# Moving the S5 coefficient arithmetic to GpSimd, one layer earlier

## The diff under test

GpSimd computes the angles while the mLSTM layer runs and the powers, the coefficients and the base tables during the feed-forward block after it. ScalarE's Exp and Sin go into that block between its second and third step, and so does a reciprocal on VectorE. The loads of B and C are issued after the first piece of layer norm 7 in place of its last. VectorE clears two buffers, scr(9) and scr(3), so that the two sets of B tiles don't share one; the C tiles come first. The first rotation table is made in half of scr(7), from the time at which the first unit of u is projected; table 1 waits for the transposes of the first B tiles, whose buffer it takes.

```diff
-            return (high if n in HG_LN + GLU_LN else hT_r), low
+            if n == S5_TURN:
+                return scr_r(4).rearrange("p (j t) -> p j t", j=KT), low
+            return (high if n in HG_LN + GLU_LN else hT_r), low
...
 def glu_steps_of(eng, g, one, beside=None):
     for s in range(2):
         one(eng, g, s)
+    if beside:
+        beside(eng)
     with eng.Fori(0, g.loops) as i:
...
 # ml_act, after the exponential of ml_D
+    act.wait_ge(sem("s5_steps"), 1)
+    a.activation(s5["dt"], s5["dt"], ACT.Exp).then_inc(sem("s5_acts"), 1)
+    act.wait_ge(sem("s5_acts"), done("s5_acts"))
 # ml_pool
+    g.dma_start(s5_ldt[:, :], W["s5_log_dt_2"][0].partition_broadcast(P))...
...
+    s5_angles_pool(pool)         # last in ml_pool
...
+def s5_turns_act(act):           # beside glu_act of the mLSTM layer
+    act.wait_ge(sem("s5_steps"), 2)
+    a.activation(s5["mag"], s5["tmp"], ACT.Exp)...
+    a.activation(s5["sin"], s5["r"], ACT.Sin)...
+    a.activation(s5["half"], s5["r"], ACT.Sin, scale=0.5).then_inc(sem("s5_acts"), 1)
+def s5_den_dve(dve):             # beside glu_dve of the mLSTM layer
+    ...                          # parity of ident, two reductions
+    v.reciprocal(s5["den"], s5["den"]).then_inc(sem("s5_den"), 1)
+def s5_angles_pool(pool):        # den, th, n, r, tmp: tensor_tensor and tensor_scalar on 128x32
+    ...
+def s5_coefs_pool(pool):         # s5_pow by seven squarings, then cr, ci, car, cai
+    pool.wait_ge(sem("s5_acts"), 2)
+    ...
+    s5_base_pool(pool)           # base tables, now in hT_
...
 def s5_pool(pool):
-    pool.wait_ge(sem("ln_done"), LN_PARTS * S5_TURN)
+    pool.wait_ge(sem("ln_done"), LN_PARTS * (S5_TURN - 1) + 1)
     ...                          # loads of B and C
-    pool.wait_ge(sem("s5_pow"), 1)
-    ...                          # base tables
     for q in range(KT):
-        if q >= 2:
+        if q == 0:
+            pool.wait_ge(psum_ready, job("s5", "u", 0))
+        if q == 1:
+            pool.wait_ge(psum_ready, job("s5", "bTa", 3))
+        if q >= 3:
             pool.wait_ge(sem("s5_x"), q - 1)
-        tab, tiles = s5_tab[q % 2], slice(QT * q, QT * (q + 1))
+        tab, tiles = s5_tables(q), slice(QT * q, QT * (q + 1))
...
 def s5_dve(dve):
     for i in range(2):
         unit_low(dve, plan["s5_in"] + i)
-    ...                          # all of the coefficient steps,
-    ...                          # with unit_low of units 2 and 3 after s5_pow
+    dve.wait_ge(sem("s5_pow"), 2)
+    v.memset(scr(9), 0.0)...
     v.memset(scr(3), 0.0)...
+    unit_low(dve, plan["s5_in"] + 2)
     dve.wait_ge(sem("s5_landed"), 16 * 4)
-    b_tiles(car, cai)
     ...                          # C tiles
-    dve.wait_ge(psum_ready, job("s5", "bTa", 3))
-    b_tiles(cr, ci)
+    unit_low(dve, plan["s5_in"] + 3)
+    b_tiles(s5_bst_a, car, cai)
+    b_tiles(s5_bst, cr, ci)
```

More of the change, by code:

```diff
@@ L669, in glu_dve_step, with glu_steps_of @@
             dve.tensor_tensor(lo, hid, hi, ALU.subtract).then_inc(sem("glu_hid_done"), 1)
-        def glu_steps_of(eng, g, one):
+        def glu_steps_of(eng, g, one, beside=None):
             for s in range(2):
                 one(eng, g, s)
+            if beside:
+                beside(eng)
             with eng.Fori(0, g.loops) as i:
@@ L688, in glu_ahead_dve, with glu_act, glu_dve @@
             glu_low(dve, g, "up", 0)
[L690 to L694, removed]
+        def glu_act(act, g, beside=None):
+            glu_steps_of(act, g, glu_act_step, beside)
+        def glu_dve(dve, g, beside=None):
+            glu_steps_of(dve, g, glu_dve_step, beside)
         def wait_glu(g):
@@ L2779, in build @@
         s5_u, s5_BT, s5_CT, s5_y = scr(0), m16(scr(1)), m16(scr(2)), scr(3)
-        s5_bst = scr(3).rearrange("p (r j g c) -> p r j g c", r=2, j=S5_TILES, g=2)
+        s5_bst, s5_bst_a = (scr(n).rearrange("p (r j g c) -> p r j g c", r=2, j=S5_TILES, g=2) for n in (3, 9))
         s5_braw = scr(6, 1024).rearrange("p (r j c) -> p r j c", r=2, c=S5_C)
@@ L2792, in two_quads, with s5_tables @@
             return [quad(scr(b, UNIT // 2, i * (UNIT // 2))) for i in range(2)]
-        s5_tab, s5_w, s5_g = two_quads(4), two_quads(6), two_quads(7)
+        s5_tab, s5_w, s5_g = two_quads(9), two_quads(6), two_quads(7)
+        def s5_tables(q):
+            return s5_g[1] if q == 0 else s5_tab[q % 2]
         s5_BT_a, s5_CT_a = m16(scr(8)), m16(scr(5))
@@ L2800, in build @@
         names = ("dt", "mag", "th", "n", "r", "sin", "half", "den", "cr", "ci", "tmp", "nr")
-        s5 = {k: small[:, 288 + 32 * i:320 + 32 * i] for i, k in enumerate(names)}
-        s5_parity = small[:, 700:702]
+        s5 = {k: small[:, 336 + 32 * i:368 + 32 * i] for i, k in enumerate(names)}
+        s5_parity = small[:, 282:284]
         s5_pow = sb("s5_pow", [P, 2, 8, S5_TILES])
         s5_ldt = small[:, 704:704 + S5_G]
-        s5_pt = scr(9, 512).rearrange("p (r a t) -> p r a t", r=2, a=QT)
+        s5_pt = hT_[:, 0, 512:1024].rearrange("p (r a t) -> p r a t", r=2, a=QT)
         S5_DOUBLED = 4
         S5_BASE = 1 << S5_DOUBLED
-        s5_base_pt = scr(9, 512).rearrange("p (r a t) -> p r a t", r=2, a=S5_TILES)
-        s5_base = scr(9, 1024, 1024).rearrange("p (r a t) -> p r a t", r=2, a=S5_TILES)
+        s5_base_pt = hT_[:, 0, 512:1024].rearrange("p (r a t) -> p r a t", r=2, a=S5_TILES)
+        s5_base = hT_[:, 0, 1024:2048].rearrange("p (r a t) -> p r a t", r=2, a=S5_TILES)
         def declare_s5():
             t = tiles_of("u", 4, "act")
-            for name in ("bTa", "cT", "bT"):
+            for name in ("cT", "bTa", "bT"):
                 t += tiles_of(name, 4, "act")
@@ L2828, in s5_pe @@
             project_channels(pe, "s5", "u", 4, base, hT_parts(S5_TURN), turned(S5_TURN))
-            b16 = scr(3).rearrange("p (m n) -> p m n", n=P)
-            c16 = scr(5).rearrange("p (m n) -> p m n", n=P)
-            for k, (name, src) in enumerate((("bTa", b16), ("cT", c16), ("bT", b16))):
+            b16, a16, c16 = (scr(n).rearrange("p (m n) -> p m n", n=P) for n in (3, 9, 5))
+            for k, (name, src) in enumerate((("cT", c16), ("bTa", a16), ("bT", b16))):
                 pe.wait_ge(sem("s5_bcT"), k + 1)
@@ L2912, in s5_act @@
                     unit_high(act, plan["s5_in"] + 2 + i)
-            for name, dst in (("bTa", s5_BT_a), ("cT", s5_CT), ("bT", s5_BT)):
+            for name, dst in (("cT", s5_CT), ("bTa", s5_BT_a), ("bT", s5_BT)):
                 for i in range(4):
@@ L2940, in s5_act @@
                 act.wait_ge(act_took, act_reads.next())
+        def s5_turns_act(act):
+            a = act
+            act.wait_ge(sem("s5_steps"), 2)
+            a.activation(s5["mag"], s5["tmp"], ACT.Exp).then_inc(act_step, 1)
+            act.wait_ge(act_step, act_steps.next())
+            a.activation(s5["sin"], s5["r"], ACT.Sin).then_inc(act_step, 1)
+            act.wait_ge(act_step, act_steps.next())
+            a.activation(s5["half"], s5["r"], ACT.Sin, scale=0.5).then_inc(sem("s5_acts"), 1)
+            act.wait_ge(sem("s5_acts"), done("s5_acts"))
@@ new lines, in s5_den_dve @@
+        def s5_den_dve(dve):
+            v = dve
+            ev = ident[:, :].rearrange("p (a b c) -> p a b c", b=2, c=S5_C)
+            for b in range(2):
+                v.tensor_reduce(s5_parity[:, b:b + 1], ev[:, :, b, :], AX.XY, ALU.add).then_inc(dve_step, 1)
+                dve.wait_ge(dve_step, dve_steps.next())
+            dve.wait_ge(sem("s5_steps"), 2)
+            v.reciprocal(s5["den"], s5["den"]).then_inc(sem("s5_den"), 1)
+            dve.wait_ge(sem("s5_den"), done("s5_den"))
@@ new lines, in s5_angles_pool @@
+        def s5_angles_pool(pool):
+            g = pool
+            dt, th_, n_, r_, tmp, den = (s5[k] for k in ("dt", "th", "n", "r", "tmp", "den"))
+            pool.wait_ge(sem("s5_ldt_landed"), 16)
+            l2 = s5_ldt[:, :].rearrange("p (j g) -> p j g", g=2)
+            g.tensor_copy(dt[0:64, :], l2[0:64, :, 0]).then_inc(pool_step, 1)
+            pool.wait_ge(pool_step, pool_steps.next())
+            g.tensor_copy(dt[64:P, :], l2[64:P, :, 1]).then_inc(sem("s5_steps"), 1)
+            pool.wait_ge(sem("s5_steps"), done("s5_steps"))
+            g.tensor_tensor(den, s5_are, s5_are, ALU.mult).then_inc(pool_step, 1)
+            pool.wait_ge(pool_step, pool_steps.next())
+            g.tensor_tensor(tmp, s5_aim, s5_aim, ALU.mult).then_inc(pool_step, 1)
+            pool.wait_ge(pool_step, pool_steps.next())
+            g.tensor_tensor(den, den, tmp, ALU.add).then_inc(pool_step, 1)
+            pool.wait_ge(pool_step, pool_steps.next())
+            pool.wait_ge(sem("s5_acts"), 1)
+            g.tensor_tensor(th_, s5_aim, dt, ALU.mult).then_inc(pool_step, 1)
+            pool.wait_ge(pool_step, pool_steps.next())
+            g.tensor_scalar(n_, th_, 1.0 / (2 * math.pi), None, ALU.mult).then_inc(pool_step, 1)
+            pool.wait_ge(pool_step, pool_steps.next())
```

(201 more changed lines are left out.)

39 lines of the change are left out of this document (2 added, 37 removed).

## What the kernel has to compute

```python
def _s5_mixer(x, w_in, a_re, a_im, log_dt, b_re, b_im, c_re, c_im, d_skip, w_out):
    u = x @ w_in
    dt = jnp.exp(log_dt)[:, None]                  # 64 groups
    mag = jnp.exp(a_re * dt)                       # 64 groups x 64 states
    abar_re = mag * jnp.cos(a_im * dt)
    abar_im = mag * jnp.sin(a_im * dt)
    den = a_re * a_re + a_im * a_im
    coef_re = ((abar_re - 1) * a_re + abar_im * a_im) / den
    coef_im = (abar_im * a_re - (abar_re - 1) * a_im) / den
    bbar_re = coef_re[..., None] * b_re - coef_im[..., None] * b_im
    bbar_im = coef_re[..., None] * b_im + coef_im[..., None] * b_re
    ...  # h[t] = abar * h[t-1] + bbar u[t] (complex), y = Re(c h)
    y = jax.nn.gelu(y + d_skip * u)
    za, zb = jnp.split(y @ w_out, 2, axis=-1)
    return za * jax.nn.sigmoid(zb)

for i in range(DEPTH_2):                           # mixers: hgrn, mlstm, s5, hgrn
    x = _layernorm(ALPHA_2 * x + mixer_i(x), ln_g[i, 0], ln_b[i, 0])
    x = _layernorm(ALPHA_2 * x + _swiglu(x, ...), ln_g[i, 1], ln_b[i, 1])
```

## The kernel as it stood

| what | value |
|---|---|
| time, median of 3 runs | 3031.07 us (3029.19 to 3031.32) |
| profiled execution, its own time | 3036.98 us |
| span of its trace | 3035.4 us |
| PE, DVE, ACT, POOL busy | 93%, 51%, 30%, 7% of the span |
| granted TensorE clock, mean | 0.967 of full speed |
| mLSTM's feed-forward block, 2040 to 2080 us | PE busy 40.00 of 40.00 us |
| start of the S5 layer, 2198 to 2222 us | PE busy 17.97, DVE 17.87 of 24.00 us |
| S5, 2222 to 2242 us | PE 9.91, DVE 18.44, POOL 17.91 of 20.00 us |
| S5 loop, 2265 to 2371 us | PE 90.49, DVE 100.33, POOL 62.16 of 106.00 us |

### One profiled run, no edit

How to read it: one execution, slowest core, us unless ns; L and a number is a source line. 1 busy time by engine, 2 the same in 40 slices (tenths; PEclk the granted TensorE clock), 3 DMA queues, 4 the chain that set the end, 5 groups by cost and what they waited for, 6 DMA issues and landing times.

```text
span 3035.4 us, 41561 instructions
## 1 busy us (share of the span) xinstructions
PE 2816.0 (93%) x16726; PEld 2081.6 (69%) x16728; DVE 1557.3 (51%) x2133; ACT 911.9 (30%) x1020; POOL 214.0 (7%) x309
## 2 busy tenths in 40 slices
PE   8888999999899999998898999999969999999998
PEld 8787444444685444443797888888756878898887
DVE  7865211111673111111677656676589575576754
ACT  4523111110441101100533444444320344353442
POOL 2000000000000000000021000000066000012000
PEclk9998999999999999999999999999978999999999
DMA  9204799999636999999533554345520345542550
GB/s 316 99 1 167 324 422 422 422 422 417 214 126 265 422 422 422 422 422 400 188 111 110 181 192 150 120 160 189 180 70 1 102 161 183 165 141 82 167 182 26
DMA packets 274118, 681.86 MB, mean 225 GB/s; under 512 B 10984, under 2 KB 207856, under 8 KB 223296
## 3 DMA queue, kind: packets, MB, share of 16 engines
q1 hardware_dynamic: 266080, 639.79, 56.7%
q0 software_dynamic: 7904, 40.19, 3.7%
HBM read 678.88 MB, written 1.05 MB: 224 GB/s over the span
## 4 chain that ended last, share of the span: by engine, by line
PE 63%; DMA 18%; DVE 15%; issue 2%; ACT 1%; SPq 0%; POOL 0%; DVEq 0%; ACTq 0%; POOLq 0%
DMA ring<-moe_w 17%; PE psum L571 11%; PE psum L1684 8%; PE psum L334 7%; PE psum L587 7%; PE psum L318 6%; PE psum L572 5%; PE psum L348 5%; PE psum L1709 3%; PE psum L1667 1%; PE psum L2272 1%; DVE scratch L3181 1%; DVE ring_r L286 1%; DVE scratch L847 1%; DVE h L503 1%
## 5 line engine op out<-in xcount | busy, mean ns | idle before, releaser
L571 PE MATMUL psum<-scratch_r,scratch_r 128*128 128x512 f32 x1408 | 499.1, 399 | 1.7 <-DVE scratch_r L431 1.6
L1684 PE MATMUL psum<-ring,scratch 128*64 128x512 f32 x2016 | 450.2, 595 | 42.7 <-DMA ring<-moe_w 42.7
L572 PE MATMUL psum<-scratch_r,ring_r 128*128 128x256 f32 x1408 | 395.3, 281 | 0.0
L1684 PEld LDWEIGHTS psum<-ring,scratch 128*64 128x64 f32 x2016 | 146.6, 137 | 320.3 <-issue 316.3
L571 PEld LDWEIGHTS psum<-scratch_r,scratch_r 128*128 128x128 f32 x1408 | 264.5, 188 | 70.3 <-DVE scratch_r L431 5.0
L627 DVE TENSOR_TENSOR ring_r<-ring,scratch_r 128x2048 fp32r<-128x2048 f32 x132 | 294.8, 2285 | 19.4 <-ACT scratch_r L620 19.2
L1883 DVE SCALAR_TENSOR_TENSOR hT_r<-psum,small,hT_r 128x512 fp32r<-128x512 f32 x66 | 46.5, 746 | 453.5 <-ACT hT_r L1822 453.5
L572 PEld LDWEIGHTS psum<-scratch_r,ring_r 128*128 128x128 f32 x1408 | 265.9, 189 | 1.4
L620 ACT CAST scratch_r<-ring 128x2048 fp32r<-128x2048 f32 x132 | 247.1, 1913 | 60.6 <-PE psum L587 60.4
L286 DVE TENSOR_TENSOR ring_r<-ring,scratch_r 128x2048 fp32r<-128x2048 f32 x88 | 203.2, 2321 | 102.2 <-ACT scratch_r L281 100.9
L587 PE MATMUL psum<-scratch_r 128*128 128x512 f32 x704 | 218.9, 392 | 2.4 <-DVE scratch_r L669 2.4
(11 more groups left out here) (522 smaller groups left out, 4192.9 us busy)
## 6 DMA issues: line engine op xcount, KB each, us to landing
ring<-moe_w SPq DMA_DIRECT2D x372, 1024.0 KB, 20.4
ring<-ffn_w_gate_up SPq DMA_DIRECT2D x88, 1024.0 KB, 5.1
ring<-ffn_w_down SPq DMA_DIRECT2D x44, 1024.0 KB, 4.8
ring<-hgrn_w_in SPq DMA_DIRECT2D x32, 1024.0 KB, 5.6
scratch<-moe_w POOLq DMA_DIRECT2D x24, 1024.0 KB, 11.2
ring<-a_w_in SPq DMA_DIRECT2D x16, 1024.0 KB, 13.1
ring<-mlstm_w_in SPq DMA_DIRECT2D x12, 1024.0 KB, 5.3
ring<-kv_w SPq DMA_DIRECT2D x8, 1024.0 KB, 12.1
```

Source lines behind the costliest of these rows:

```text
L571: pe.matmul(bank, w[0][:, j, fc], both[:, :, j, :], start=(j == 0), stop=False)
L572: mm = pe.matmul(bank[:, 0:T], w[1][:, j, fc], both[:, 0, j, :], start=False, stop=(j == KT - 1))
L1684: mm = pe.matmul(psum[c, k, :], xg[:, j, c], ws[x][:, i, k, :], start=(j == 0), stop=(j == KT - 1))
```

## A guess before measuring

VectorE was taken to set the pace from layer norm 7 to the scan loop; 20.9 - 1.8 - 3.0 + 1.75 + 1.5 gave about 19.4 us saved, with 1 us allowed for hosted work: 3012.7 us, range 3008 to 3019.

## Timing with the edit

The edit saved 0.66% of the run time.

| kernel | median of its runs | beside it |
|---|---|---|
| before | 3030.87 us (3029.19 to 3031.32, 4 runs) | |
| changed | 3011.40 us (3010.82 to 3012.55, 4 runs) | ratio 0.9934, 95% interval 0.9919 to 0.9948 |

What follows compares the result with a forecast made beforehand.

Steps and rivals of the forecast that it cites:

- coefficient steps leave: Between layer norm 7 and the scan loop: two coefficient stretches, 14.7 and 6.2 us, together 20.9 us, leave VectorE's path.
- second clearing: On VectorE before the scan loop: one more buffer clearing is added, 1.8 us.
- waits for the casts: VectorE before the loop: third low part starts some 1.5 us after the clearings, fourth waits about as long; 3.0 us.
- wait for the transposes: VectorE before the loop: the 1.75 us wait for the first transposes goes, as the B tiles get two buffers.
- GpSimd less in the way: Before the loop: GpSimd's base tables no longer run beside the first tiles; 1.5 us gained in the sum.
- the tables stay ahead: Before the scan loop: table 0 needs some 15 us from 2208.5 and the loop starts near 2242.
- The strongest way to a slower time: Feed-forward block: late GpSimd angles stall ScalarE, starving TensorE some 27 us, giving about 3039 us; slower 0.03.
- The 1 us that was allowed for the hosted work: Feed-forward block: moved activations, table loads and reciprocal fit idle halves, GpSimd barely slows subtractions; 1 us allowed for all.
- The loop kept its length: Scan loop after the tiles: the prediction said the loop itself keeps its length.

## Looking back

### Why the prediction was right

The prediction was 3012.7 us, faster, with a range of 3008 to 3019; measured were 3011.4 us, from 3030.87. Its mechanism held; that the stage came within 1 us of the sum is in part luck, as three terms missed by about 1 us each and partly cancel.

**The cause: VectorE's coefficient steps were on the path, and left it.** The prediction said that VectorE paces the layer from norm 7 to the scan loop and that two stretches of coefficient steps, 14.7 and 6.2 us, leave it. With those steps put back on VectorE, the low parts of the third and fourth unit of weights among them as before and the rest of the change kept, the kernel took 3030.10 us against 3034.08 for the kernel before on the same chip (ratio 0.9995, interval 0.9984 to 1.0006), and the way from the first two low parts (VectorE's subtractions that split a unit of weights for TensorE) to the scan loop was 54.3 us again (before 54.6, changed 34.2). The rearrangement of buffers and tiles without the move gains nothing that shows.

**The terms of the sum.** From the traces before and after, along that way; the casts are ScalarE's high parts, for which the third and fourth low part wait:

| term | predicted, us | measured, us | read as |
|---|---|---|---|
| coefficient steps leave | -20.9 | -20.9 | rows of the trace before; none is left after |
| second clearing | +1.8 | +2.6 | two take 4.40 (2207.26 to 2211.66), one took 1.80 |
| waits for the casts | +3.0 | +2.0 | 0.79 and 1.19 |
| wait for the transposes | -1.75 | -1.75 | gone |
| GpSimd less in the way | -1.5 | -2.7 | B tiles 15.1 to 13.1, last products of the C tiles 8.4 to 7.6 |
| all | -19.4 | -20.3 | 54.6 to 34.2 (0.5 in small terms) |

The rows behind the fourth and fifth term are, in the kernel before, the starts of the first B tiles, of the second B tiles and of the last products, and in the changed kernel GpSimd's first and last step on table 0 and its first on table 1, with one of VectorE's products between:

```profile
2233.85 0.80 DVE L3103 TENSOR_TENSOR scratch<-scratch,small 128x512 f32<-128x512 f32 x1
...
2245.28 0.81 DVE L3103 TENSOR_TENSOR scratch<-scratch,small 128x512 f32<-128x512 f32 x1 [1.75 <-PE psum L2837]
...
2252.73 1.64 DVE L3134 TENSOR_TENSOR scratch<-scratch,small 128x1024 f32<-128x1024 f32 x1
```

```profile
2209.28 0.54 POOL L3105 COPY scratch<-hT 128x64 f32<-128x64 f32 x2 [11.23 <-PE psum L318]
...
2223.54 1.07 POOL L3074 TENSOR_TENSOR scratch<-scratch,hT 128x256 f32<-128x256 f32 x1
...
2225.19 0.69 DVE L3144 TENSOR_TENSOR scratch<-scratch,small 128x512 f32<-128x512 f32 x1
...
2230.99 1.50 POOL L3105 COPY scratch<-hT 128x64 f32<-128x64 f32 x2 [6.38 <-PE psum L2848]
```

Three terms were mis-sized, by about 1 us each and in both directions. The clearing was priced at its busy time, but gaps of 0.38 and 0.49 us stand before the two (2207.64 plus 1.76 is 2209.40, and the second starts at 2209.90). The wait for the first cast, 0.79 us where 1.5 were expected, was shorter because the clearings ended later: these are the same microseconds, counted once in each term. The second, 1.19, was 0.3 shorter. The relief was the largest miss, and its 1.5 us had not been worked out from a row: GpSimd had finished table 0 at 2224.6 and stood still until 2231, during which VectorE's products on 128x512 took 0.69 us, and before that, beside GpSimd, about 1.0.

**The arrangement, which the sum took for granted, is worth about 6 us.** With the coefficients alone moved, and the old order of tiles, one B buffer and tables as before, the kernel took 3016.36 us against 3010.51 for the change on the same chip. In its trace VectorE stood 3.68 and 3.23 us for ScalarE's casts and 1.46 us for the transposes:

```profile
2209.33 2.40 DVE L286 TENSOR_TENSOR ring_r<-ring,scratch_r 128x2048 fp32r<-128x2048 f32 x1 [3.68 <-ACT scratch_r L281]
2214.96 2.29 DVE L286 TENSOR_TENSOR ring_r<-ring,scratch_r 128x2048 fp32r<-128x2048 f32 x1 [3.23 <-ACT scratch_r L281]
...
2229.88 0.83 DVE L3119 TENSOR_TENSOR scratch<-scratch,small 128x512 f32<-128x512 f32 x1 [1.46 <-PE psum L2844]
```

An earlier run of the same kernel on another chip shows 5.19, 3.32 and 1.56 us. The 1.5 us that the prediction gave to each cast were what it expected to be left of these waits with work put into them; the two clearings and the C tiles filled them to 0.79 and 1.19. Without that filling, the move alone took 14.0 us off the stage in that earlier run, against 20.3 for the whole change.

**The first table under the projection is needed for the full gain.** The prediction said that the tables stay ahead: table 0 ran from 2209.28 to 2224.61, 15.3 us, and the loop started at 2241.50. Started only after the first B transposes, as the buffer of the other tables, in which the first B tiles lie, would ask for, it made VectorE stand 7.96 us before the loop, and the kernel took 3014.92 us, 4.4 more than the change on that chip.

**The strongest way to a slower time did not come.** It was that GpSimd's angles come so late that ScalarE starves TensorE in the feed-forward block, for some 27 us; no row stood behind that size, and no run here shows it. The angles were done at 1942.7, in the mLSTM layer; ScalarE came for them at 2031. The rows of ScalarE there:

```profile
2030.95 1.28 ACT L2946 ACT_TABLE_LOAD   x1
2032.25 0.23 ACT L2946 ACTIVATE small<-small 128x32 f32<-128x32 f32 x1
2032.49 1.28 ACT L2948 ACT_TABLE_LOAD   x1
2033.79 0.23 ACT L2948 ACTIVATE small<-small 128x32 f32<-128x32 f32 x1
2034.05 0.23 ACT L2950 ACTIVATE small<-small 128x32 f32<-128x32 f32 x1
2034.53 1.28 ACT L622 ACT_TABLE_LOAD   x1 [0.25 <-ACT small L2950]
...
2042.04 1.28 ACT L645 ACT_TABLE_LOAD   x1
```

These are four table loads, and two more follow as the loop of the block comes round (2098.14 before a cast, 2109.22 before the activation); the kernel before has none of the six. They take 7.7 us of ScalarE, and the block didn't get longer: from the end of norm 6 to the end of norm 7's last piece it took 194.5 us in the kernel before, in the changed one, and with the steps put back on VectorE (for the changed one, the starts of that step of the norm are 2003.72 and 2198.22). The 1 us that was allowed for the hosted work was not needed.

**What didn't move.** The loop kept its length: from its first product to the start of the last step of its eighth round 109.7 us before and 109.3 after. From the end of its last scan (2368.77 and 2348.76) to the first BATCH_NORM_AGGREGATE of the next norm passed 66.7 and 65.4 us, so nothing behind the loop took the stage's 20 us back.

### What to carry to other kernels

When the engine that paces a stage does a long chain of tiny steps on data known long before, move the chain to an engine that stands idle in an earlier stage; in the block paced by TensorE it cost nothing here, although GpSimd was busy 35 of 40 us there. Then look for the waits that the chain had covered: the move alone gained 14.0 us of the 20.3 in this stage, and the rest came from putting other ready work into those waits and from a second buffer. It held only because the next producer started early: with the first table started late, the stage took 5.8 us longer. Price such a move by the stage in the traces: single runs of one kernel differed by up to 15 us on one chip here.

### What the runs showed of the hardware that was not expected

GpSimd's small steps were stretched ninefold beside VectorE's subtractions. In the changed kernel's feed-forward block, steps on 128x32 values took 0.24 to 0.29 us, and those that met one of VectorE's low parts took about as long as that:

```profile
2037.72 0.24 POOL L3019 TENSOR_TENSOR small<-s_pow 128x32 f32<-128x32 f32 x1
2038.04 2.18 POOL L3021 TENSOR_TENSOR s_pow<-s_pow,small 128x32 f32<-128x32 f32 x1
2040.30 2.18 POOL L3023 TENSOR_TENSOR s_pow<-s_pow 128x32 f32<-128x32 f32 x1
2042.57 2.21 POOL L3025 TENSOR_SCALAR s_pow<-s_pow 128x32 f32<-128x32 f32 x1
2044.86 0.24 POOL L3017 TENSOR_TENSOR s_pow<-s_pow 128x32 f32<-128x32 f32 x1
```

In those 7 us VectorE did three low parts; ahead of them stand three others, beside which GpSimd was idle:

```profile
2022.25 6.69 DVE L629 TENSOR_TENSOR ring_r<-ring,scratch_r 128x2048 fp32r<-128x2048 f32 x3
...
2037.77 6.86 DVE L629 TENSOR_TENSOR ring_r<-ring,scratch_r 128x2048 fp32r<-128x2048 f32 x3 [3.36 <-ACT scratch_r L622]
```

That is three steps of GpSimd beside three subtractions of about 2.29 us each, one step to a subtraction. VectorE lost 0.2 us in 6.9 by it (three took 6.69 where GpSimd was idle). The Trainium skill (SBUF — State Buffer, Who interferes with whom) says that a VectorE instruction with two inputs in SBUF contends with a GpSimd instruction that reads SBUF, and that the port pair which the two engines share is held as an exclusive lock. The trace agrees, with 0.24 us against 2.18. Where the two engines' instructions are of like length, the price falls on VectorE as well: its B products on 128x512 took 0.69 us alone and 0.98 to 1.10 beside GpSimd's steps on 128x256, which took 0.61 us alone and 0.94 there. So in these traces a chain of small steps was cheap to host beside long VectorE instructions that are off the path, at 0.2 us in 6.9, and table steps of like length beside short ones on the path cost 0.3 to 0.4 us on 0.69.
